# Filler matmuls in TensorE's waits, a reordered router and a finer last turn in a two-layer mixer and MoE trunk

## What was changed

Dummy matmuls on a zeroed tile (`keep_warm`) are issued at five places where TensorE would wait: at the start, behind the transposes of the first token tile ahead of each router, and at the start of layer 1. The out projection and the LayerNorm behind it go by token tile instead of by half width. ScalarE splits a token tile right when it is ready. The group selection of the router is done with a top-8 and a match instead of pairwise comparisons, and the load counts go to matmuls of their own behind the position matmuls. The gate and up weights of slots 0, 1 and 2 of the last turn are loaded in halves, as those of slots 3 and 4 were before. The overflow loop (its body is unchanged) stands ahead of the last group, and the LayerNorm waits for parts of the last scatter.

```diff
+            def keep_warm(n):
+
+                for _ in range(n):
+                    pe.matmul(ps[:, 7, :], place[:, 0, 0:P], place[:].rearrange("p u t -> p (u t)"), start=True, stop=True)
...
+            pe.wait_ge(zeros_ok, 1)
+            keep_warm(11)
             pe.wait_ge(ident_in, 16)
             turn_x(0, 0)
+            keep_warm(3)
             xT_wait(0, 0)
...
-            for c in range(HALVES):
-                for tt in range(TT):
-                    pe.wait_ge(oT_ev, 3 + tt)
+            for tt in range(TT):
+                pe.wait_ge(oT_ev, 3 + tt)
+                for c in range(HALVES):
                     out_unit(0, c, tt, range(4, HEADS))
...
                     turn_x(2 * layer + 1, tt)
-                    if tt == 1:
+                    if tt == 0:
+                        keep_warm(4)
+                    else:
                         shared_gate_up(0, range(1, 2))
...
-                    pe.matmul(pos[:, NE:2 * NE], before, chosen[:, 1, :], start=False, stop=True)
+                    t = pe.matmul(pos[:, NE:2 * NE], before, chosen[:, 1, :], start=False, stop=True)
+                    t.then_inc(pos_ps, 1)
+                    pe.wait_ge(dup_ok, layer + 1)
                     for tt in range(TT):
-                        pe.matmul(ps[:, 0, P:P + NE], ones, chosen[:, tt, :], start=(tt == 0), stop=(tt == TT - 1))
+                        pe.matmul(ps[:, 4, 0:NE], ones, chosen[:, tt, :], start=(tt == 0), stop=(tt == TT - 1))
...
-                    t.then_inc(pos_ps, 1)
+                    t.then_inc(load_ps, 1)
...
+                    pe.wait_ge(sh_hid, TT * layer + 1)
+                    gate_up_quarter(g, 0, gates)
                     turn_shared(0)
-                    gate_up_quarter(g, 0, gates)
...
-                    scatter(g - 1, 1 - u, 1)
+                    if not last:
+                        scatter(g - 1, 1 - u, 1)
...
-                step(TURNS - 1, 0)
-                step(TURNS - 1, 1, last=True)
+                step(TURNS - 1, 0, closing=True)
+                scatter(base + GROUPS - 2, 0, 1)
+                overflow()
+                step(TURNS - 1, 1, closing=True, last=True)
                 scatter(base + GROUPS - 1, 1, 1, last=True)
...
-                pe.drain().then_inc(moe_ps, 1)
...
+            keep_warm(14)
             for tt in range(TT):
                 turn_x(2, tt)
+                keep_warm(4)
                 xT_wait(2, tt)
...
-            pe.wait_ge(proj_ev, 28)
-            for tt in range(TT):
+                pe.wait_ge(proj_ev, 28)
                 out_unit(1, 1, tt, range(HEADS))
...
-                    if tt == 1 and n % 2 == 0:
-                        split_x(0)
+                    if n % 2 == 0:
+                        act.wait_ge(x_ready, 2 * n + tt + 1)
+                        split_x(tt)
                     if n < 3:
                         xT_copy(n + 1, tt)
-                if n % 2 == 0:
-                    split_x(1)
...
-                    dve.wait_ge(moe_ps, n // 2 + 1)
+                    dve.wait_ge(moe_ps, 3 * (n // 2) + 1)
                     for tt in range(TT):
-                        for half in range(HALVES):
-                            t = nc.vector.bn_stats(stats[:, tt, half, :], ps[:, tt * HALVES + half, :])
+                        nc.vector.bn_stats(stats[:, tt, 0, :], ps[:, tt * HALVES, :])
+                    for tt in range(TT):
+                        dve.wait_ge(moe_ps, 3 * (n // 2) + 2 + tt)
+                        t = nc.vector.bn_stats(stats[:, tt, 1, :], ps[:, tt * HALVES + 1, :])
...
+                for tt in range(TT):
+                    t = nc.vector.max(group8[:, tt, :], g_sum[:, tt * NG:(tt + 1) * NG])
+                link(t)
+                link(nc.vector.memset(group8[:, :, TOPG:], NO_MATCH))
+                for tt in range(TT):
+                    t = nc.vector.match_replace(out=g_rank[:, tt * NG:(tt + 1) * NG], in_to_replace=group8[:, tt, :],
+                                                in_values=g_sum[:, tt * NG:(tt + 1) * NG], imm_value=-3.3e38)
+                link(t)
+                link(tt_op(g_pen, g_rank, g_sum, ALU.not_equal))
+                link(nc.vector.copy_predicated(kept.rearrange("p a (g e) -> p (a g) e", e=GE),
+                                               g_pen.bitcast(I32)[:, :, None].broadcast_to([P, TT * NG, GE]), groups))
```

More of the change, by code:

```diff
@@ L255, in build_trunk @@
         top8 = part(small, 48, TT, 8)
+        group8 = part(small, 236, TT, 8)
         w_sum = small[:, 64:66]
@@ L288, in build_trunk @@
         first_in = sem("first_in")
-        tail_gu_in, tail_dn_in = ([sem(f"tail_{n}_in{i}") for i in range(2)] for n in ("gu", "dn"))
+        tail_gu_in, tail_dn_in = ([sem(f"tail_{n}_in{s}") for s in range(5)] for n in ("gu", "dn"))
         dn_in = [sem(f"dn_in{s}") for s in range(5)]
@@ L343, in last_use @@
             name, layer, c = ITEMS[k]
-            return {"in": (proj_ps, 12 * layer + 2 * c + 2), "out": (outp_ps, 4 * layer + 2 * c + 2),
+            return {"in": (proj_ps, 12 * layer + 2 * c + 2), "out": (outp_ps, 4 * layer + c + 3),
                     "sgu": (gu_ps, GROUPS * layer + GROUPS - 1), "dn0": (dn_ps, 2 * GROUPS * layer + 2 * GROUPS - 2)}[name]
@@ L434, in load_group, with load_gate_halves, load_last_turn @@
                     sp.dma_start(down_of(s), expert_dn(layer, e[s])).then_inc(dn_in[s], 16)
-            def load_last_group(layer):
-                g = layer * GROUPS + GROUPS - 1
-                e = [expert_at(NE - 2 + i) for i in range(2)]
+            def load_gate_halves(layer, g, slots):
+                e = {s: expert_at(NE - TURN + s) for s in slots}
                 sp.wait_ge(gu_ps, g - 1)
-                for part_, arrived in enumerate((gu_in[3:5], tail_gu_in)):
+                for part_, landed in enumerate((gu_in, tail_gu_in)):
                     cols = slice(part_ * GU // 2, (part_ + 1) * GU // 2)
-                    for i in range(2):
-                        sp.dma_start(gate_up_of(3 + i)[:, cols], expert_gu(layer, e[i])[:, cols]).then_inc(arrived[i], 16)
-                sp.wait_ge(dn_ps, 2 * g - 2)
-                for half, arrived in enumerate((dn_in[3:5], tail_dn_in)):
+                    for s in slots:
+                        sp.dma_start(gate_up_of(s)[:, cols], expert_gu(layer, e[s])[:, cols]).then_inc(landed[s], 16)
+                return e
+            def load_last_turn(layer):
+                g = layer * GROUPS + GROUPS - 2
+                e = load_gate_halves(layer, g, (0, 1, 2))
+                sp.wait_ge(dn_ps, 2 * g - 2)
+                for s in (0, 1, 2):
+                    sp.dma_start(down_of(s), expert_dn(layer, e[s])).then_inc(dn_in[s], 16)
+                g += 1
+                e = load_gate_halves(layer, g, (3, 4))
+                sp.wait_ge(dn_ps, 2 * g - 2)
+                for half, landed in enumerate((dn_in, tail_dn_in)):
                     cols = slice(half * BANK, (half + 1) * BANK)
-                    for i in range(2):
-                        dst, src = (v.rearrange("p (f n) -> p f n", f=FT)[:, :, cols] for v in (down_of(3 + i), expert_dn(layer, e[i])))
-                        sp.dma_start(dst, src).then_inc(arrived[i], 16)
+                    for s in (3, 4):
+                        dst, src = (v.rearrange("p (f n) -> p f n", f=FT)[:, :, cols] for v in (down_of(s), expert_dn(layer, e[s])))
+                        sp.dma_start(dst, src).then_inc(landed[s], 16)
             sp.dma_start(cst[:, 0:P], consts[:, 0:P]).then_inc(ident_in, 16)
@@ L470, in _ @@
                 if layer == 1:
-                    sp.wait_ge(moe_ps, layer)
+                    sp.wait_ge(moe_ps, 3 * layer)
                     sp.wait_ge(route_ok, layer)
@@ L504, in _ @@
                         load_group(layer, it, u)
-                load_group(layer, TURNS - 1, 0)
-                load_last_group(layer)
+                load_last_turn(layer)
                 if layer == 0:
@@ L514, in _ @@
                 with sp.If(n > 0):
-                    sp.wait_ge(dn_ps, 2 * GROUPS * (layer + 1))
+                    sp.wait_ge(dn_ps, 2 * GROUPS * (layer + 1) - 2)
                     with sp.Fori(0, n) as i:
@@ L759, in gate_up @@
                     if last and j == J // 2:
-                        for i in range(2):
-                            pe.wait_ge(tail_gu_in[i], 16 * (g // GROUPS + 1))
+                        for s in slots:
+                            pe.wait_ge(tail_gu_in[s], 16 * (g // GROUPS + 1))
                     for s, a, b in tiles:
@@ L794, in down @@
                 elif last:
-                    for i in range(2):
-                        pe.wait_ge(tail_dn_in[i], 16 * (g // GROUPS + 1))
+                    for s in slots:
+                        pe.wait_ge(tail_dn_in[s], 16 * (g // GROUPS + 1))
                 tiles = [(s, a, a + LIGHT) for s, a in zip((slots[0],) + slots, range(0, P, LIGHT))] if len(slots) == 3 else \
@@ L812, in scatter @@
```

(72 more changed lines are left out.)

41 lines of the change are left out of this document (12 added, 29 removed).

## What the kernel has to compute

```python
for layer in range(DEPTH):                      # DEPTH = 2
    h = diff_attention(x, ...) if layer % 2 == 0 else hgrn2(x, ...)   # both end in  o @ w_out  (1024 x 1024)
    x = layer_norm(ALPHA * x + h, ln_gain[layer, 0], ln_bias[layer, 0])
    h = moe(x, ...)
    x = layer_norm(ALPHA * x + h, ln_gain[layer, 1], ln_bias[layer, 1])

def route(xf, w_router, bias):
    scores = jax.nn.sigmoid(xf @ w_router)                            # 256 x 64
    choice = (scores + bias).reshape(T, N_GROUPS, N_EXPERTS // N_GROUPS)
    group_score = jnp.sum(lax.top_k(choice, 2)[0], axis=-1)
    _, top_groups = lax.top_k(group_score, TOPK_GROUP)                # 4 of 8
    group_mask = jnp.any(jax.nn.one_hot(top_groups, N_GROUPS, dtype=jnp.bool_), axis=1)
    choice = jnp.where(group_mask[:, :, None], choice, -jnp.inf).reshape(T, N_EXPERTS)
    _, idx = lax.top_k(choice, TOP_K)                                 # 8 experts
    w = jnp.take_along_axis(scores, idx, axis=-1)
    return idx, w / (jnp.sum(w, axis=-1, keepdims=True) + 1e-20) * ROUTED_SCALE

def swiglu(x, w_gate_up, w_down):                                     # 1024 -> 2*256 -> 1024
    gate, up = jnp.split(x @ w_gate_up, 2, axis=-1)
    return (jax.nn.silu(gate) * up) @ w_down
# moe(x) = sum over the 8 chosen experts of w * swiglu(x, expert)  +  swiglu(x, shared)
```

## Baseline

| | before |
|---|---|
| median of 3 runs | 1323.18 us (1319.81 to 1325.15) |
| profiled execution | 1323.38 us, span 1321.6 us |
| PE busy | 1230.3 us (93%) |
| DVE, ACT busy | 290.9 us (22%), 317.3 us (24%) |
| chain that ended last | PE 68%, DMA 25%, DVE 3%, ACT 2% |
| HBM read | 453.37 MB, 344 GB/s over the span |
| 260 to 635 us (experts of layer 0) | DMA share 1.01, PE busy 350.90 of 375.00 us |
| 160 to 185 us (router of layer 0) | DMA share 0.39, granted clock 0.93 |
| 635 to 660 us (end of layer 0) | DMA share 0.72, granted clock 0.86 |

### Its profile

One profiled execution on the slowest core, in us unless ns is written; L12 is line 12 of the kernel. 1 busy time (PEld: TensorE's weight loads), 2 busy tenths in 40 slices (PEclk: granted clock), 3 DMA queues, 4 the chain that ended last, 5 costly groups with the idle time before them and its releaser, 6 DMA issues.

```text
span 1321.6 us, 19306 instructions
## 1 busy us (share of the span) xinstructions
PE 1230.3 (93%) x7481; PEld 624.6 (47%) x7482; DVE 290.9 (22%) x662; ACT 317.3 (24%) x753; POOL 0.2 (0%) x4
## 2 busy tenths in 40 slices
PE   8998999999999889899799999999999998898996
PEld 3444445444444434444378554454444444344442
DVE  1223441111111101101305833511111111111013
ACT  1234222212222112221114531222122221122211
POOL 0000000000000000000000000000000000000000
PEclk9999999999999989999899999999999999899998
DMA  7363659999999999999763337699999999999994
GB/s 283 129 255 131 265 193 361 423 427 425 424 424 425 425 427 425 423 426 423 304 237 129 129 121 280 228 368 423 427 425 422 424 428 425 425 424 423 429 421 170
DMA packets 63904, 455.12 MB, mean 344 GB/s; under 512 B 5728, under 2 KB 6128, under 8 KB 30576
## 3 DMA queue, kind: packets, MB, share of 16 engines
q1 hardware_dynamic: 63856, 454.44, 84.0%
HBM read 453.37 MB, written 1.05 MB: 344 GB/s over the span
## 4 chain that ended last, share of the span: by engine, by line
PE 68%; DMA 25%; DVE 3%; ACT 2%; issue 1%; SPq 1%; PEldq 0%; PEld 0%; DVEq 0%
PE ps L763 21%; DMA odd<-in_moe_w_gate_up 13%; DMA w_gu<-in_moe_w_gate_up 12%; PE ps L560 10%; PE ps L802 8%; PE ps L735 5%; PE ps L571 4%; PE ps L813 4%; PE ps L587 4%; PE ps L907 1%; PE ps L778 1%; PE ps L896 1%; PE ps L822 1%; PE ps L545 1%; PE ps L785 1%
## 5 line engine op out<-in xcount | busy, mean ns | idle before, releaser
L1161 ACT ACTIVATE work<-ps 128x256 f32<-128x256 f32 (+3 forms) x252 | 119.7, 476 | 622.1 <-PE ps L763 438.0
L763 PE MATMUL ps<-odd,work 128*64 128x512 f32 x832 | 189.7, 609 | 26.0 <-DMA odd<-in_moe_w_gate_up 26.0
L763 PE MATMUL ps<-stream,work 128*32 128x512 f32 x768 | 179.6, 622 | 20.8 <-DMA w_gu<-in_moe_w_gate_up 18.3
L763 PE MATMUL ps<-w_gu,work 128*32 128x512 f32 x768 | 179.6, 623 | 0.0
L560 PE MATMUL ps<-stream,xT 128*128 128x512 f32 x320 | 147.6, 613 | 3.1 <-ACT xT L1161 1.9
L1824 DVE TENSOR_TENSOR y_lo<-ps,y_hi 128x512 fp32r<-128x512 f32 x104 | 71.9, 692 | 301.1 <-ACT y_hi L1161 301.1
L1819 DVE SCALAR_TENSOR_TENSOR work<-work,small,ps 128x256 f32<-128x256 f32 x52 | 25.0, 481 | 482.1 <-ACT work L1161 466.7
L763 PEld LDWEIGHTS ps<-odd,work 128*64 128x64 f32 x832 | 64.1, 140 | 138.5 <-issue 138.4
L735 PE MATMUL ps<-pick,x_hi 128*128 128x256 f32 x416 | 113.7, 306 | 0.6 <-DVE pick L1700 0.6
L763 PEld LDWEIGHTS ps<-stream,work 128*32 128x32 f32 x768 | 52.4, 114 | 126.4 <-issue 122.5
L735 PEld LDWEIGHTS ps<-pick,x_hi 128*128 128x128 f32 x416 | 78.9, 190 | 62.2 <-issue 62.2
(11 more groups left out here) (217 smaller groups left out, 1035.6 us busy)
## 6 DMA issues: line engine op xcount, KB each, us to landing
w_gu<-in_moe_w_gate_up SPq DMA_DIRECT2D x48, 2048.0 KB, 22.5
odd<-in_moe_w_gate_up SPq DMA_DIRECT2D x44, 2048.0 KB, 24.7
w_dn<-in_moe_w_down SPq DMA_DIRECT2D x52, 1024.0 KB, 25.7
odd<-in_moe_w_down SPq DMA_DIRECT2D x48, 1024.0 KB, 23.0
stream<-in_moe_w_gate_up SPq DMA_DIRECT2D x24, 2048.0 KB, 17.4
stream<-in_moe_w_down SPq DMA_DIRECT2D x24, 1024.0 KB, 23.7
odd<-in_moe_w_gate_up SPq DMA_DIRECT2D x16, 1024.0 KB, 16.1
stream<-in_hgrn_w_in SPq DMA_DIRECT2D x8, 2048.0 KB, 8.1
```

Source lines behind the costliest of these rows:

```text
L763: t = pe.matmul(ps[a:b, bank, :], xg[:, u, j, a:b], gate_up_of(s)[:, j * BANK:(j + 1) * BANK], start=(j == 0), stop=(j == J - 1))
L1161: return nc.scalar.activation(out_, in_, func, **kw)
```

## Measured

Change in run time: -0.7%.

The kernel after takes 1312.94 us (median of 6 runs, 1311.55 to 1315.19) against 1323.12 us before: 10.2 us less, ratio 0.993 with a 95% interval of 0.9915 to 0.9945. It lies within the forecast range of 1297 to 1315 us, 7 us above the 1306 us predicted. The profiled execution took 1313.1 us, with a span of 1311.3 us; PE is busy for 1233.5 us (before 1230.3), and 453.34 MB were read from HBM (before 453.37).

What follows compares the result with a forecast made beforehand. It took TensorE and the DMA engines to bound the kernel (chain 68% PE, 25% DMA). Terms 2.4 + 2.5 + 5.7 + 3.0 + 7.4 = 21 us, of which 17 taken off: 1306 us, range 1297 to 1315.

Steps and rivals of the forecast that it cites:

- The DMA-bound expert stage hands a lead on: Expert stage: at DMA share 1.01 its length is fixed by bytes, so it moves only as a whole with the router result.
- Start: First projection: fillers raise the clock during the wait for x, claimed to save 2.4 us.
- Router stage: From out projection to first expert matmuls: claimed to become 5.7 us shorter in layer 0 and 3.0 in layer 1.
- the order and the early split: Router stage: projection by token tile and x_hi, x_lo out of the scores' way, 3.3 us in layer 0, 0.6 in layer 1.
- the routing steps: Router stage, per layer: shorter group selection and counts off the way to the positions 2.0 us, quarter moved ahead 0.4.
- Start of layer 1: Behind layer 0: fillers warm the projection there and, with faster transposes, save 2.5 us.
- Last turn: Last turn of the expert stage: weight halves and a shorter tail, claimed to save about 3.7 us per layer.
- the tail: Behind the last group: first-half statistics (1.3 us), parts of the scatter and the branch (0.7 us) leave it, per layer.
- the halves: Last turn: gate and up weights in halves end it 3 us sooner, about 1.7 let through, per layer.
- a little: Last turn: the forecast's unquantified cost of the branch moved ahead of the last group.
- the reserve: Whole kernel: 17 of the 21 us counted on, since fillers may overrun a wait and the moved branch costs a little.

## Review

### Why the prediction had the sign and the main mechanism, and counted too much

**The main cause of the gain is the router stage, by 7.1 of 10.3 us in the traces.** TensorE no longer stands idle between the out projection and the first expert matmuls: in 31 us of it it was idle for 4.1 us before and 0.65 us after. With the old routing steps (pairwise comparison of the groups, load counts ahead of the signal to the positions) and the old order of the out projection with its late split put back together, and all else as after, the kernel took 1319.9 us against 1312.9, that is, 7.0 us of the 10.2 were gone; in its trace, one of the shorter executions of that kernel, the two router stages are 5.4 us longer. The rest is smaller: without any filler 1315.2 us, with the old last turn 1315.3.

**The DMA-bound expert stage hands a lead on.** This was forecast and held nearly in full: 6.2 us of lead at the first expert matmuls of layer 0 were 5.7 us in the middle of the part bound by TensorE, and still 5.7 us once each group waited for its weights. From 260 us on the expert weights stream at a DMA share of 1.01, so what is gained ahead of them is kept.

**Start: right.** The forecast was 2.4 us for a warm first projection. Its first eight instructions fell from 6.44 to 3.67 us, and the next steps came 2.74 us earlier; with no fillers anywhere they came 3.1 us later again.

**Router stage: the parts were added where they overlap.** The forecast counted 3.3 us in layer 0 (0.6 in layer 1) for the order and the early split, whose three parts as it names them (1.2, 1.96 and 1.61 us) add up to 4.8 without a word on the difference, and 2.4 us per layer for the routing steps. The stage is the longer of two paths. One is VectorE's chain of routing steps. The other is 14 instructions of the shared expert (6.1 us) that stand between the router's matmuls and the position matmuls in TensorE's order. Together the two changes bring VectorE about 1 us ahead of TensorE, and that is lost. With the routing steps alone undone the stage was 1.3 us longer in each layer; with the order alone undone, 1.2 and 0.0; with both undone, 3.5 and 1.9, where 5.7 and 3.0 had been forecast for the two. A second slip: the split of the second token tile (2.17 us on ScalarE) now stands ahead of the copy of its transpose, which the router's matmuls wait for, so it moved onto the path from which it was meant to go; ScalarE starts this copy 0.3 us in layer 0 and 0.8 us in layer 1 after the transposes are done. The stages as a whole gained 5.1 and 2.0 us. That the 5.1 is so near the forecast 5.7 is in part luck: 1.6 us of it come from two groups of matmuls that no longer run at half the clock (3.44 us before, 1.82 with both parts undone and the fillers kept), for which the forecast had no term in this stage.

**Start of layer 1: another transfer ended the wait.** 2.5 us were forecast for a warm projection. Its first token tile did run in 7.1 us instead of 8.85, but the next weights are only asked for when `x` is ready and take 15.8 us to land, so TensorE then waited 1.55 us for them. The lead grew by 1.0 us.

**Last turn: the tail was a bad trade, and the halves gave more than was counted.** 3.7 us per layer were forecast, 1.7 for the halves and 2.0 for the tail; 1.7 and 2.4 came, experts and turn together. The path to the down step of the group of three became 2.7 us shorter in layer 0 and 2.8 in layer 1: gate and up in halves was done early, and then the down weights of the same group ended the wait. The tail behind the last group's down became 1.5 us shorter in layer 1. But the scatter and the branch that were moved ahead of the last group made the stretch ahead of its gate and up 1.8 and 1.6 us longer, and TensorE, which had done that scatter while the hidden part of the last group was made ready, now stands idle there for 0.99 us. The forecast had put this at "a little". All six traces with the new last turn show this exchange, so its tail gains nothing; no run separates it from the halves. Nor are the halves a fixed gain: where the gate and up ahead of the turn ran at the lower clock (two of the six traces), they brought 0.5 us in layer 1 instead of 2.8. And the 1.7 us that gate and up lost to a lower clock before is no fixed cost either: with whole weights it ran 7.07 us in one layer and 8.77 us in the other of one and the same execution.

**4.7 us were lost where nothing was changed, and the forecast had no term for it.** In the recurrence of layer 1 TensorE stood still twice, for 1.41 and 1.43 us, with nothing to wait for but its own instructions. All five traces that hold every filler, whatever else they undo, have these two gaps (1.26 to 1.70 us each); the trace without any filler and the one before have none over 0.4 us. That the gaps come with the fillers is shown, since taking all of them out gave 3.1 us back there; by which mechanism is not. With only the 22 fillers at the start of layer 1 taken out, one gap went, and the kernel took 1313.1 us, as after: they bring 1.9 us and cost 2.1, each read from one trace. The other 1.7 us lie in the attention stage, where eight instructions of the out projection took 4.78 us at a granted clock of 0.80 instead of 3.44. Over the eight traces this took 3.44 us four times and 4.48 to 5.53 us four times. The three traces with the old order of the out projection all have 3.44 us, but so has one of the five with the new order, and up to there TensorE runs the same work in both. Chance is likely, the order is not excluded, and no run isolates it.

The sum of the terms was 21 us, from which 4 were held back for trouble. With the terms as measured, 2.7 + 7.1 + 1.0 + 4.1 = 15 us, and 4.7 lost elsewhere, it is 10.3. That 1312.9 us still lies in the range, 2 us from its upper end, owes something to the reserve, which was meant for other losses than the 4.7 us that came.

### What to carry to other kernels

Two savings in a row on one engine's chain add up only until another engine's ordered work is the longer path; ask of the sum, not of each part, what stands ahead of the next matmul in TensorE's own order. A filler is worth its wait only where the wait is long enough for the clock to fall and no transfer ends it next, and since it lengthens TensorE's instruction stream, look behind it for gaps that name no releaser. Ahead of a stage that is bound by DMA nearly every microsecond counts (5.7 of 6.2 us here), if it is ahead of what starts the stream. Work that is moved out of a tail has to be priced where it lands: a scatter that had filled a wait of TensorE cost 1.6 us ahead of the last group and left that wait empty.

### What the runs showed of the hardware that was not expected

**The supply of instructions is the likely cause of TensorE's gaps.** The instruction queue moved 0.57 MB in 35 packets, 16 KB each. In the level stage, whose matmuls are short and many, a block was fetched every 3 to 8 us. The two gaps after follow fetches at 743.5 and 764.5 us, both of which fell into a weight transfer of over 410 GB/s; before, the fetches of 754.0 (365 GB/s) and 771.5 us (430 GB/s) fell into one as well, and the gap behind the second was only 0.32 us; without any filler a fetch at 767.5 us met 418 GB/s, and the gap behind it was 0.25 us. In all traces the fetch ahead of each gap of over 1 us met transfers of 385 to 438 GB/s. So a busy DMA goes with every gap, but is not enough for one; what else has to meet was not isolated, and the profile does not say for which engine a block was fetched. The Trainium skill, "Runtime: NRT & Kernel Launch", section "Instruction fetch mechanics", says that instructions are refilled in blocks of 16 KiB by a DMA queue of the sequencer's own, and calls the cost mostly hidden. The traces agree on the size, and if the gaps are such fetches, they show 1.3 to 1.7 us in the level stage, and 2.73 us once in a last group, where it is not hidden.

**The clock after a wait is not a fixed price.** The same gate and up ran 7.07 us in one layer and 8.77 us in the other, each after 1.83 us without work, and the same eight instructions of the out projection 3.44, 4.78 or 5.53 us. The Trainium skill, "TensorE: Matmul & The Clock Gate", section on the HAM clock gate, says that the number of slow matmuls varies between runs of one kernel with the gate's phase. The traces agree that it varies; that the phase decides, no run here shows.

**The split of a token tile takes VectorE the same time before and after.** By the timelines of layer 0 the low part took 2.02 us before and 2.00 to 2.09 us after, where it runs beside TensorE's matmuls and ScalarE's own split. The latter took 2.06 us before and up to 2.17 us after. The chain before shows only 1.61 us for the low part, followed by 0.32 us of "issue": a piece of the chain can be shorter than its operation, so a duration is read from the timeline.
